# A sparse-attention indexer's score matmuls: two heads of a tile, alternating block by block

## The chip, the core and the metric

One core of a Trainium2 chip runs the whole program. Its engines work side by side and meet at semaphores: TensorE multiplies matrices and writes to PSUM, ScalarE applies functions such as relu and copies results out of PSUM, VectorE adds and compares, GpSimd copies and gathers, SyncE issues transfers. The metric is the device time of one execution in microseconds, lower is better.

## What is computed

The kernel is one step of a decoder layer: a prompt of 512 tokens and eight sequences that each get one new token, with attention over selected keys and an SSD branch in parallel, then a feed-forward network. Everything is float32. The change lies in the indexer, which scores every prompt token against every earlier key before the best 256 are selected:

```python
def index_scores(iq, iw, ik):      # 16 indexer heads of 64 channels, one shared key of 64
    s = jax.nn.relu(jnp.einsum('bthd,bsd->bths', iq, ik)) * (IDX_DIM ** -0.5)
    return jnp.einsum('bths,bth->bts', s, iw)
```

For each head the scores of tokens against keys go through a relu, are multiplied by the token's weight for that head, and are summed over the 16 heads. Four blocks of 128 tokens make the prompt. Block 0 needs no scores, since all its keys are selected; blocks 1, 2 and 3 see 256, 384 and 512 keys.

## The kernel before

The program is written by hand for each engine, with waits on semaphores; nothing is scheduled by a planner, so each engine runs its instructions in the order of the text. The stage at hand has eight tiles, a loop over k of four iterations with j = 0 and 1 in each. A tile holds two heads, since a head has 64 channels: in the tile's copy `iqslot[j]` the even head (h = 0) lies on partitions 0 to 63, the odd one (h = 1) on 64 to 127, and the keys stand in `ik2` twice, once in each half. A matmul of one head and one block b takes 64 rows of the array, its stationary operand is the head's 128 tokens of that block, and `EXT[b]` keys (256, 384, 512) stream past. The result goes to PSUM bank 1 + 3h + b, so the even head has banks 2, 3, 4 and the odd one 5, 6, 7. In the trace each float32 matmul is two MATMUL instructions, each with its LDWEIGHTS: 48 matmuls are 96 of each.

Four engines pass a tile along:

- GpSimd copies the tile's two heads into `iqslot[j]` (L1860) when the matmuls of two tiles earlier are done, and raises `iq_in_slot`.
- TensorE (L642 to L651, in `index_scores(pe)`) waits for the copy and, before each head, for `relu_done`: the three relus of the same head of the tile before, which free the three banks. Each matmul raises `idx_done`.
- ScalarE (L1169 to L1177) applies the relu from PSUM into `rl`, which has room for two heads: even head blocks 1, 2, 3, then odd head blocks 1, 2, 3. Each relu waits for `idx_done`, and the first of a head also for `idx_added`: VectorE's three additions of the same head of the tile before. Each raises `relu_done`.
- VectorE (L1502 to L1511) multiplies each by the weight column in `tok` and adds it to the scores `sc`, in ScalarE's order, and raises `idx_added`. Each addition waits for the relu and for the additions of the head before.

`relu_done` and `idx_added` start at HEAD = 4, `idx_done` at TILE = 7, so that the first waits are met at once. VectorE can't start its additions before it has prepared the decode operands (L1490 to L1499), one of which comes by a transfer.

Behind the stage TensorE's `decode_scores` (L653 to L693) waits for all 48 relus (`relu_done` at HEAD + 48). It then turns gathered decode keys and runs the next dense projections (L351, the helper `dense`) in between. VectorE goes on to mask the scores and select keys.

Of the kernel before, what the change touches and what calls it, by code (L numbers as in the profile page):

```python
# [50 lines left out]
HEAD, TILE = 4, 7  # L51
# [25 lines left out]
def build(nc, x_prompt, x_sample, cache_k, cache_v, cache_idx_k, state_ssm, state_conv, page_table,  # L77
# [5 lines left out]
    with ExitStack() as ctx:  # L83
# [5 lines left out]
        def S(name):  # L89

            if name not in sems:
                sems[name] = ctx.enter_context(nc.semaphore(name))
            return sems[name]
# [542 lines left out]
        def _(pe):  # L636
            def index_scores(pe):

                pe.wait_ge(S("vector_mark"), IK_READY)
                pe.wait_ge(S("dense_read"), 16)  # L640
                pe.wait_ge(S("tok_copied"), 3)
                with pe.Fori(0, 4) as k:  # L642
                    for j in range(2):
                        pe.wait_ge(S("iq_in_slot"), 2 * k + j + 1)
                        for h in range(2):
                            pe.wait_ge(S("relu_done"), HEAD + 12 * k + 6 * j + 3 * h - 3)
                            for b in (1, 2, 3):
                                mm = pe.matmul(ps[:, 1 + 3 * h + b, 0:EXT[b]],
                                               iqslot[j][64 * h:64 * h + 64, b * P:(b + 1) * P],
                                               ik2[64 * h:64 * h + 64, 0:EXT[b]], start=True, stop=True)  # L650
                                mm.then_inc(S("idx_done"), 1)  # L651
# [105 lines left out]
            for s in range(3):  # L757
                pe.wait_ge(w_in_slot[3 + s], 16)
                for j in range(2):
                    dense(pe, N_QKV + 2 * s + j, j, block_of(3 + s, j), xns)  # L760
            index_scores(pe)
            decode_scores(pe)
            pe.wait_ge(S("gatT_ready"), OPEN + 2 * NB)
# [354 lines left out]
        def _(act):  # L1118
# [50 lines left out]
            with act.Fori(0, 4) as k:  # L1169
                for j in range(2):  # L1170
                    for h in range(2):
                        for b in (1, 2, 3):
                            act.wait_ge(S("idx_done"), TILE + 12 * k + 6 * j + 3 * h + b)
                            if b == 1:
                                act.wait_ge(S("idx_added"), HEAD + 12 * k + 6 * j + 3 * h - 3)
                            act.activation(rl[:, h, X0[b]:X0[b] + EXT[b]], ps[:, 1 + 3 * h + b, 0:EXT[b]],
                                           ACT.Relu).then_inc(S("relu_done"), 1)  # L1177
# [813 lines left out]
```

## Time and profile before

| | us |
|---|---|
| three timed runs, median | 1763.58 |
| lowest and highest | 1763.26, 1765.01 |
| profiled execution, its span | 1790.0 |
| TensorE busy in it | 1685.6 |
| VectorE busy in it | 764.1 |
| ScalarE busy in it | 400.6 |
| the stage: first matmul to last relu | 149.6 to 186.5 |

The times of three runs are without the profiler. The profiled execution is a separate one; the longest time at hand for it is its own span, and no other time of it is given. Starts in the trace count from the span's start. A busy TensorE is not a TensorE at its peak: matmuls are pipelined and their ends are modelled. PEclk is the clock that TensorE was granted, as a share of its full 2.4 GHz; 0.50 is 1.2 GHz. A stretch with idle time on an engine costs something only where that engine is the one waited for.

### The profile page before, as it was taken

Reading aid. Unit: us, or ns where it says so; the run is one execution under the profiler, and the core shown is the slowest. Engines: PE = TensorE matmul, PEld = TensorE weight load, DVE = VectorE, ACT = ScalarE, POOL = GpSimd, SP = SyncE. Lnnn points to the kernel's source line nnn. Section 1 sums busy time; section 2 is a strip of 40 time slices with the busy share of each in tenths; the row PEclk is TensorE's granted clock in tenths of the full one; section 3 lists DMA queues with packets and bytes.
Section 4 is the critical chain, followed back from the end, with each engine's and each line's share of the span. In section 5 each row is a group of like instructions: output and inputs, shape, how many; then the busy total and the mean of one; then the engine's idle time right before and its main releaser. Section 6 shows DMA issues by size and latency. Waiting matters only on the chain. (4 is left out here: it accounts for less than half of the span.)

```text
span 1790.0 us, 21883 instructions
## 1 busy us (share of the span) xinstructions
PE 1685.6 (94%) x8411; PEld 1430.7 (80%) x8411; DVE 764.1 (43%) x1192; ACT 400.6 (22%) x855; POOL 217.7 (12%) x224
## 2 busy tenths in 40 slices
PE   6998998999999999999889799999999999999997
PEld 5886876887777778878768688888788888888886
DVE  3314886179989999898871000001120101000002
ACT  3013236224334342243320010000211111110002
POOL 1000110024122231241221500000000000000000
PEclk8998989999999999999999879899999999999997
DMA  6111122223313313221224404122212222221201
GB/s 196 47 36 48 47 66 79 72 68 83 95 54 97 97 54 96 56 72 47 78 71 139 123 1 141 48 71 83 82 48 71 83 81 70 70 65 56 92 0 48
DMA packets 153482, 131.12 MB, mean 73 GB/s; under 512 B 11410, under 2 KB 149938, under 8 KB 153410
## 3 DMA queue, kind: packets, MB, share of 16 engines
q1 hardware_dynamic: 150610, 121.93, 22.6%
q0 software_dynamic: 2816, 8.39, 1.6%
q8 instruction: 42, 0.69, 0.2%
q14 instruction: 14, 0.11, 0.0%
HBM read 117.26 MB, written 13.27 MB: 73 GB/s over the span
## 5 line engine op out<-in xcount | busy, mean ns | idle before, releaser
L351 PE MATMUL ps<-xn,ring 128*128 128x260 f32 x4160 | 945.4, 387 | 7.6 <-DVE xn L434 3.3
L351 PEld LDWEIGHTS ps<-xn,ring 128*128 128x128 f32 x4160 | 789.4, 191 | 134.2 <-issue 3.8
L351 PE MATMUL ps<-work,ring 128*128 128x260 f32 x960 | 210.7, 382 | 0.0
L351 PEld LDWEIGHTS ps<-work,ring 128*128 128x128 f32 x960 | 182.4, 190 | 28.0
L351 PE MATMUL ps<-ssm_o,ring 128*128 128x260 f32 x512 | 120.9, 399 | 2.8 <-issue 2.8
L351 PEld LDWEIGHTS ps<-ssm_o,ring 128*128 128x128 f32 x512 | 102.2, 200 | 20.4 <-issue 3.4
L1800 DVE TENSOR_TENSOR xT<-xT,work 128x520 f32<-128x520 f32 x16 | 11.2, 700 | 192.3 <-ACT work L1398 192.3
L1907 POOL TENSOR_TENSOR ring<-ring 128x512 f32<-128x512 f32 x32 | 40.5, 1265 | 331.8 <-ACT ring L1261 331.8
L1814 DVE SCALAR_TENSOR_TENSOR work<-work 128x520 f32 (+1 forms) x22 | 15.4, 700 | 145.9 <-ACT work L1413 145.9
L1596 DVE MAX8 work<-work 8x8 f32<-8x2049 f32 x32 | 72.8, 2273 | 0.6
L1601 DVE FIND_INDEX8 dix<-work 8x8 uint32<-8x2049 f32 x32 | 72.8, 2274 | 0.0
L1603 DVE MATCH_REPLACE8 work<-work 8x2049 f32<-8x2049 f32 x32 | 72.5, 2266 | 0.0
L1818 DVE TENSOR_TENSOR work<-work 128x520 f32 (+1 forms) x22 | 15.4, 700 | 130.8 <-ACT work L1417 130.8
L1635 DVE SCALAR_TENSOR_TENSOR work<-work 128x512 f32<-128x512 f32 x96 | 67.0, 769 | 7.3 <-ACT work L1271 7.3
L1734 DVE SCALAR_TENSOR_TENSOR work<-work 128x520 f32<-128x520 f32 x8 | 5.6, 700 | 136.7 <-ACT work L1351 114.5
L351 PE MATMUL ps<-uT,ring 128*128 128x260 f32 x256 | 59.6, 395 | 0.4 <-DVE uT L1784 0.4
L351 PEld LDWEIGHTS ps<-uT,ring 128*128 128x128 f32 x256 | 50.4, 198 | 8.7 <-DVE uT L1784 0.5
L1257 ACT ACTIVATE ring<-ps,work 128x128 f32<-128x128 f32 x128 | 36.5, 367 | 79.3 <-PE ps L910 79.3
L1398 ACT ACTIVATE work<-ps 128x520 f32<-128x520 f32 x16 | 9.7, 603 | 194.4 <-PE ps L351 194.4
L1231 ACT ACTIVATE work<-ps 128x520 f32<-128x520 f32 x32 | 18.2, 593 | 129.1 <-PE ps L351 129.1
L1790 DVE SCALAR_TENSOR_TENSOR work<-work 128x520 f32<-128x520 f32 x8 | 5.6, 700 | 91.8 <-ACT work L1387 91.8
L1417 ACT ACTIVATE work<-ps 128x520 f32<-128x520 f32 x22 | 13.3, 604 | 134.8 <-PE ps L351 134.8
(299 smaller groups left out, 1711.6 us busy)
## 6 DMA issues: line engine op xcount, KB each, us to landing
ring<-in_w_in SPq DMA_DIRECT2D x34, 1024.0 KB, 5.3
ring<-in_w_ffn_gate SPq DMA_DIRECT2D x11, 1024.0 KB, 5.3
ring<-in_w_ffn_up SPq DMA_DIRECT2D x11, 1024.0 KB, 5.3
ring<-in_w_in SPq DMA_DIRECT2D x16, 512.0 KB, 5.3
work<-in_state_ssm SPq DMA_DIRECT2D x16, 512.0 KB, 6.3
out<-work SPq DMA_DIRECT2D x16, 512.0 KB, 4.0
ring<-in_w_ssm_br SPq DMA_DIRECT2D x8, 1024.0 KB, 6.5
ring<-in_w_ffn_down SPq DMA_DIRECT2D x8, 1024.0 KB, 5.1
```

Of the source, the lines that this page charges most:

```text
L351: mm = pe.matmul(ps[0:m, 2 * pair + h, 0:TH], lhs[k], rhs[k][:, h * TH:(h + 1) * TH], start=(k == 0), stop=(k == len(lhs) - 1))
L1231: act.activation(two(raw[:, i, 3:T + 3]), tile_out(i % 2), ACT.Copy).then_inc(S("dense_read"), 1)
L1257: act.activation(M2[:, c % 2, r * P:(r + 1) * P], abc[:, r * P:(r + 1) * P], ACT.Relu, scale=-1.0, bias=atg[:, c, r:r + 1]).then_inc(S("E_ ...
L1417: act.activation(two(stage[:, j, :]), tile_out(j), ACT.Copy).then_inc(S("dense_read"), 1)
L1596: v.max(best, row).then_inc(S("dtop_max"), 1)
L1601: v.max_index(dix[:], best, row).then_inc(S("dtop_index"), 1)
L1603: v.match_replace(row, best, row, -3.3e38).then_inc(S("dtop_cut"), 1)
L1635: v.scalar_tensor_tensor(xc[:, i, 0:SEQ], raw[:, i, t:t + SEQ], cw[:, 5 * i + t:5 * i + t + 1], xc[:, i, 0:SEQ], ALU.mult, ALU.add).then_i ...
L1800: v.tensor_tensor(xT[:, n, :], xT[:, n, :], stage[:, n % 2, :], ALU.add).then_inc(S("res_added"), 1)
L1814: v.scalar_tensor_tensor(hs[j], gate[:, j, :], 1.0, hs[j], ALU.add, ALU.mult).then_inc(S("silu_h"), 1)
L1818: v.tensor_tensor(hs[j], hs[j], stage[:, j, :], ALU.mult).then_inc(S("hid_ready"), 1)
L1907: g.tensor_tensor(m, m, CBm[:, c:c + 1, :].broadcast_to((P, 4, P)), ALU.mult).then_inc(S("M_ready"), 1)
```

## The change

On TensorE the loop over blocks goes outside and the loop over heads inside. The order of the matmuls in a tile was even 1, even 2, even 3, odd 1, odd 2, odd 3, and becomes even 1, odd 1, even 2, odd 2, even 3, odd 3. The wait for free banks stands before each block in place of before each head: before block b, `relu_done` has to have reached b - 3 past the end of the tile before, so block 1 waits for four of its six relus, block 2 for five, block 3 for all. ScalarE keeps its order and waits for another count: `idx_done` of 1, 3, 5 for the even head's blocks and 2, 4, 6 for the odd head's, in place of 1 to 6.

```diff
@@ in index_scores(pe), TensorE
                         pe.wait_ge(S("iq_in_slot"), 2 * k + j + 1)
-                        for h in range(2):
-                            pe.wait_ge(S("relu_done"), HEAD + 12 * k + 6 * j + 3 * h - 3)
-                            for b in (1, 2, 3):
+                        for b in (1, 2, 3):
+                            pe.wait_ge(S("relu_done"), HEAD + 12 * k + 6 * j + b - 3)
+                            for h in range(2):
                                 mm = pe.matmul(ps[:, 1 + 3 * h + b, 0:EXT[b]],
@@ ScalarE's relus
                         for b in (1, 2, 3):
-                            act.wait_ge(S("idx_done"), TILE + 12 * k + 6 * j + 3 * h + b)
+                            act.wait_ge(S("idx_done"), TILE + 12 * k + 6 * j + 2 * b + h - 1)
```

On TensorE, the first of the two tiles in a loop iteration (L646 and L648; the tile named ps is PSUM, work holds the heads and the keys, 128x256 is block 1). Here the difference, the order before with - and the one after with +:

```order
 L646 REGISTER_ALU [waits iq_in_slot]
 L648 MATMUL ps<-work 128x256 [waits relu_done]
+L648 MATMUL ps<-work 128x256
+L646 REGISTER_ALU
+L648 MATMUL ps<-work 128x384 [waits relu_done]
 L648 MATMUL ps<-work 128x384
-L648 MATMUL ps<-work 128x512
 L646 REGISTER_ALU
-L648 MATMUL ps<-work 128x256 [waits relu_done]
-L648 MATMUL ps<-work 128x384
+L648 MATMUL ps<-work 128x512 [waits relu_done]
 L648 MATMUL ps<-work 128x512
```

The odd head's 256-wide matmul moves up from fourth place to second, its 384-wide one from fifth to fourth, and the even head's 384- and 512-wide ones move back to third and fifth. Three matmuls now carry a wait for relus, in place of two.

On ScalarE the relus of a tile stand in the same order before and after, even head first; only the counts that they wait for differ:

```order
L1176 ACTIVATE ssm_o<-ps 128x256 [waits idx_added]
L1173 REGISTER_ALU
L1176 ACTIVATE ssm_o<-ps 128x384 [waits idx_done]
L1173 REGISTER_ALU
L1176 ACTIVATE ssm_o<-ps 128x512 [waits idx_done]
```

What moved against TensorE: the relu of the even head's 512-wide block was third after three matmuls and is now third after five. VectorE, GpSimd and SyncE have the same instructions in the same order.

## Rows read from the trace of the kernel before

**Rows 1.** The page: span and busy time of each engine.

```profile
span 1790.0 us, 21883 instructions
...
PE 1685.6 (94%) x8411; PEld 1430.7 (80%) x8411; DVE 764.1 (43%) x1192; ACT 400.6 (22%) x855; POOL 217.7 (12%) x224
```

**Rows 2.** Busy time by stretch; columns named in its first line.

```profile
core 0: us, PE busy (x) PEld busy (x) DVE busy (x) ACT busy (x) POOL busy (x), PEclk, DMA share, GB/s
...
155.90:160.50 4.60, 0.00 (x0) 0.00 (x0) 3.77 (x7) 1.25 (x3) 0.62 (x1) 1.00 0.00 0
160.50:170.70 10.20, 10.14 (x25) 7.10 (x26) 8.97 (x16) 5.65 (x15) 0.62 (x1) 0.50 0.00 0
170.70:185.00 14.30, 14.26 (x50) 8.15 (x47) 12.91 (x22) 9.63 (x23) 2.31 (x3) 1.00 0.00 0
...
191.20:248.70 57.50, 57.47 (x334) 51.43 (x332) 49.06 (x150) 8.78 (x17) 10.27 (x12) 1.00 0.20 56
264.00:318.00 54.00, 45.20 (x274) 34.11 (x274) 35.23 (x150) 34.65 (x88) 4.50 (x7) 1.00 0.29 85
436.90:440.40 3.50, 3.50 (x11) 2.73 (x10) 3.50 (x7) 2.17 (x9) 1.59 (x4) 0.51 0.07 19
```

**Rows 3.** Groups of instructions, 146 to 188 us: busy us, mean ns, idle before.

```profile
L1509 DVE SCALAR_TENSOR_TENSOR ssm_o<-ssm_o,work 128x512 f32<-128x512 f32 x15 | 11.5, 769 | 0.2 <-ACT ssm_o L1176 0.2
...
L1176 ACT ACTIVATE ssm_o<-ps 128x512 f32<-128x512 f32 x16 | 9.6, 603 | 3.8 <-PE ps L648 3.8
...
L1176 ACT ACTIVATE ssm_o<-ps 128x256 f32<-128x256 f32 x16 | 6.1, 382 | 12.5 <-DVE ssm_o L1509 11.3 <-PE ps L648 1.2
```

**Rows 4.** TensorE in order of time: start us, length us, line, tile, count.

```profile
149.65 0.69 PE L648 MATMUL ps<-work 64*128 64x256 f32 x2 [1.04 <-issue]
...
149.65 2.74 PE L648 MATMUL ps<-work 64*128 64x256 f32 x12 [1.04 <-issue]
...
160.56 1.22 PE L648 MATMUL ps<-work 64*128 64x256 f32 x2 [4.68 <-ACT ssm_o L1176]
...
161.57 1.48 PE L648 MATMUL ps<-work 64*128 64x384 f32 x2
```

**Rows 5.** ScalarE in order of time; in brackets the idle time before, and releaser.

```profile
151.88 1.75 ACT L1176 ACTIVATE ssm_o<-ps 128x512 f32<-128x512 f32 x4 [0.37 <-PE ps L648]
...
161.20 1.25 ACT L1176 ACTIVATE ssm_o<-ps 128x256 f32<-128x256 f32 x3 [0.70 <-DVE ssm_o L1509]
163.03 0.77 ACT L1176 ACTIVATE ssm_o<-ps 128x256 f32<-128x256 f32 x2 [0.57 <-DVE ssm_o L1509]
164.80 1.25 ACT L1176 ACTIVATE ssm_o<-ps 128x512 f32<-128x512 f32 x3 [1.00 <-PE ps L648]
```

**Rows 6.** VectorE in order of time.

```profile
165.05 1.68 DVE L1509 SCALAR_TENSOR_TENSOR ssm_o<-ssm_o,work 128x256 f32<-128x256 f32 x3 [0.16 <-DVE ssm_o L1509]
166.94 2.05 DVE L1509 SCALAR_TENSOR_TENSOR ssm_o<-ssm_o,work 128x256 f32<-128x256 f32 x3 [0.21 <-DVE ssm_o L1509]
...
170.43 0.75 DVE L1509 SCALAR_TENSOR_TENSOR ssm_o<-ssm_o,work 128x512 f32<-128x512 f32 x1 [0.22 <-ACT ssm_o L1176]
171.40 2.10 DVE L1509 SCALAR_TENSOR_TENSOR ssm_o<-ssm_o,work 128x256 f32<-128x256 f32 x3 [0.21 <-DVE ssm_o L1509]
...
187.25 1.68 DVE L1509 SCALAR_TENSOR_TENSOR ssm_o<-ssm_o,work 128x256 f32<-128x256 f32 x3 [0.21 <-DVE ssm_o L1509]
```

**Rows 7.** GpSimd in order of time.

```profile
166.90 0.62 POOL L1860 COPY work<-work 128x520 f32 x1 [10.22 <-PE ps L648]
171.41 0.62 POOL L1860 COPY work<-work 128x520 f32 x1 [3.89 <-PE ps L648]
174.31 0.85 POOL L1860 COPY work<-work 128x520 f32 x1 [2.27 <-PE ps L648]
```

**Rows 8.** TensorE after the stage, in order of time.

```profile
186.60 0.45 PE L658 MATMUL ps<-work,cst 16*128 16x128 f32 x2 [1.64 <-issue]
...
189.71 4.42 PE L351 MATMUL ps<-xn,ring 128*128 128x260 f32 x16
```

## The prediction

> **What bounds the kernel now.** The profiled execution spans 1790.0 us and TensorE is busy for 94% of it [rows 1]; the three timed runs have a median of 1763.58 us (1763.26 to 1765.01). The sum below is made against the 1790.0 us of the profiled execution and its difference is carried over to the median unchanged: 0.9 us is 0.05% in either. A difference of 0.2%, 3.5 us, is about what a measurement of this kernel can tell from no change.
>
> The edit touches only the stage from 149.6 to about 189 us. I read four views of it: busy time by stretch, groups of instructions, then each engine in order of time. The reader is to see which engine's pace the stage keeps.
>
> It is VectorE's. Its additions come in threes, one head each, and consecutive heads begin 1.89 us apart (165.05, 166.94) [rows 6], so a tile of two heads takes 3.78 us. In the whole stage VectorE waited once for ScalarE's relu, for 0.2 us [rows 3]. ScalarE waited for VectorE before its 256-wide relus, 11.3 us in all [rows 3]. TensorE, which looks full (14.26 of 14.30 us busy from 170.7 to 185.0), only streams the heads as their banks come free; from 155.9 to 160.5 it did nothing, since both heads' banks were full while VectorE had just begun [rows 2]. After that idle time its granted clock was 0.50 (the 1.2 GHz level) up to 170.7, then 1.00 again [rows 2]. In that slow stretch ScalarE did wait for TensorE: 1.00 us before the relu at 164.80 [rows 5]. A store of two heads in the relu buffer and two in PSUM absorbed it, all but the 0.2 us.
>
> What follows carries any shift one to one. Decode's first matmul, at 186.60, waits for the last relu, and from 191.2 to 248.7 TensorE is busy 57.47 of 57.50 us [rows 2, 8]. So the question is when the last relu ends.
>
> **The change part by part.** The same 48 matmuls (two instructions each) with the same operands are issued, and the same 48 relus and 48 additions. Nothing on VectorE, GpSimd or SyncE moves; on ScalarE only the numbers of its waits change. TensorE gets one wait more per tile, three in place of two; a wait already satisfied costs nothing that I can find beside matmuls of 0.4 us and more, and I take 0.
>
> *Can two heads run side by side?* The edit puts matmuls that use array rows 0 to 63 next to ones that use rows 64 to 127. The trace shows that they already overlap in the old order. The first tile's 12 instructions took 2.74 us in all, from 149.65 [rows 4]; the first head alone, from the same start, had its 512-wide result only when ScalarE took it at 151.88, that is after 2.23 us [rows 5]. The second head's three blocks, as long as the first's, cannot lie behind it in the remaining 0.5 us. So pairing adds no concurrency to speak of: it gains at most that 0.5 us per tile of TensorE time, and TensorE's time isn't what bounds. The Trainium skill (TensorE: Matmul & The Clock Gate, Part 3: Packing small matmuls — row/col tiling) says otherwise for the old order: matmuls start and end in program order. By that rule the old second head could only start behind the first one's last block, a tile would need nearly twice 2.23 us, and pairing would halve it. The 2.74 us of this trace speaks against the rule for starts, and the row decides.
>
> *What the new waits cost.* Before, the first head of a tile starts when the three relus of the first head of the tile before are done. After, the first block of both heads waits for four relus of the tile before: the three of the first head and the second head's 256-wide one; blocks 2 and 3 wait for the fifth and sixth. The second head's relus wait, as they did, until VectorE has added both heads of the tile before theirs. So both heads now start together and later than the first head used to. Queued behind the waiting matmul are the tile's other five; ScalarE waits for the first, VectorE for ScalarE.
>
> How long after its start a first head is ready: at the full clock the 256-wide block after 0.69 us [rows 4], the 512-wide one after 2.23 us (above). At the low clock, from the start at 160.56: 1.22 us for the 256-wide block, 2.49 for the 384-wide one (161.57 + 1.48 = 163.05) [rows 4], and 4.24 for the 512-wide one (164.80, where ScalarE had waited for it) [rows 5]. A relu takes 0.38 us for 256 columns and 0.60 for 512 [rows 3].
>
> *At the full clock.* Let VectorE begin a first head at T. It finished the tile two before at T - 3.99; 0.09 us later the second head's relus begin, the first is done 0.38 later, and TensorE starts 0.05 behind it: T - 3.47. The 512-wide block is there at T - 1.24, its relu is done at T - 0.64, and VectorE wants it at T + 0.93 (1.68 for a head less 0.75 for its last addition [rows 6]). That is 1.57 us to spare. Cost: 0, covered by VectorE's own pace.
>
> *At the low clock.* The same count with 4.24 gives T + 1.37, 0.44 us late, every tile. If TensorE stays low for long, its own circle sets the pace: 4.24 + 0.60 + 0.38 + 0.05, less 0.03 for relus that overlap, is 5.24 us a tile against VectorE's 3.78.
>
> *Worked through.* The first tile is free of waits and the second is computed before VectorE begins, as now. VectorE ends its first two heads as now and ScalarE begins the second head's relus of the second tile at 161.20 [rows 5]. TensorE starts the third tile at 161.20 + 0.38 + 0.05 = 161.63 in place of 160.56, at the low clock. Its 512-wide block is ready at 165.87, relu done 166.47; VectorE wanted it at 165.05 + 0.93 = 165.98, so it loses 0.5 us and ends that head at 167.25. ScalarE goes on at 166.5 with the second head, so TensorE starts the fourth tile at 166.90. The clock rises at about 170.7 as now, near the end of that tile; the relu of the 512-wide block is done at about 171.55, and its addition ends at about 172.35. In the trace of before it ended at 170.43 + 0.75 = 171.18 [rows 6]. So VectorE is 1.17 us later there. The next tile starts at 172.0 at the full clock and has its block ready 0.5 us before VectorE wants it: from there on VectorE keeps its pace again.
>
> *What comes back.* Some of VectorE's heads took longer than 1.68 us, namely 2.05 and 2.10, where a GpSimd copy began at 166.90 and 171.41; a third copy is at 174.31 [rows 6, 7]. These copies are released by a tile's last matmul. After the change the first two fall at about 166.1 and 171.3, where VectorE waits for a 512-wide block, so some of their 0.37 and 0.42 us is lost in the wait. The 0.37 is inside the 1.17 already; of the 0.42 I count half or so, 0.25, as returned. Sum: 0 + 1.17 - 0.25 = +0.9 us, that is 1763.58 + 0.9 = 1764.5. If the low clock ends one tile earlier it is about +0.1 (1763.7); if one tile later, 5.24 - 3.78 = 1.46 more, +2.4 (1766.0). Between these ends I take the middle, because the trace of before had about two tiles in its slow stretch of 10.2 us [rows 2].
>
> **The rivals.** *First, the clock stays low for the rest of the stage (slower).* Place: the third to the eighth tile. TensorE then starts tiles 5.24 us apart, the eighth at 161.63 + 5 x 5.24 = 187.8; the last relu ends at 187.8 + 4.24 + 0.60 + 1.2 = 193.9 in place of about 186.5, +7.4 us: 1771.0. It decides from the point where the pauses between tiles (about 1.0 us in 5.24 when low, 1.5 in 3.8 when high) are enough to hold or bring the clock down. For it: an idle stretch of 4.6 us did. Against it: from 264 to 318 us TensorE was busy 45.20 of 54.00 us, in short pauses, at clock 1.00 [rows 2], and at the low level a tile is dense work.
>
> *Second, the alternation costs concurrency (slower).* If blocks of the two rows' halves, once interleaved, take turns, the first head's last block waits for two more blocks. Low: 4.24 + 0.9 + 1.27, so 7.4 us a tile; full clock: half of that, so 4.3. Two low tiles lose 7.2 less the 1.75 us that the store took in, five others 0.55 each: about +8 us, 1771.8. Against it: in the old order, too, blocks of both halves were in work side by side.
>
> *Third, the rule on program order holds and the 2.74 us misleads (slightly faster).* Then pairing speeds TensorE up, but what that can give back is what VectorE lost to late relus, 0.2 us [rows 3]: 1763.4. It lands on no change as well. This is the rule of the Trainium skill (TensorE: Matmul & The Clock Gate, Part 3) weighed above.
>
> *Fourth, the clock elsewhere.* Later stages show single low stretches, such as 0.51 from 436.9 to 440.4 [rows 2]; one costs at most 1.7 us. A shift of 0.9 us may add or spare one or two: 1760.5 to 1768.
>
> **How the numbers follow.** Forecast with its one-tile neighbours, 1763.7 to 1766.0: 0.78. Clock low throughout 0.05, turns 0.04, rule on order 0.04, clock elsewhere 0.09 in both directions. The first two are slower by over 0.2%, with a fifth of the last: 0.11. Faster by over 0.2% (below 1760.1) has no source inside the stage, whose only wait on TensorE is 0.2 us: 0.03, from the last case. Same: 0.86. The range from 1762.0 to 1767.5 takes in the forecast, both its neighbours, the rule's case and most of the fourth.
>
> **What would show it.** Right: TensorE idle until about 161.6 and then 12 instructions per tile in one packet with a pause behind it; relus of the 512-wide block late only while the clock is 0.50; VectorE waiting for ScalarE some 1 to 2 us in all, near 166 and 171; first additions of the last heads about 0.9 us later; the last relu at about 187.4. Wrong: a granted clock of 0.50 after 175 us (first rival), a first head needing over 3 us at clock 1.00 (second), or VectorE below 3.78 us a tile.

## The result

| | kernel before | changed kernel |
|---|---|---|
| median of 20 runs, us | 1765.25 | 1772.78 |
| lowest, us | 1763.12 | 1763.97 |
| runs under 1768.2 us: how many, mean | 11, 1764.26 | 9, 1766.17 |
| runs of 1768.2 us and more: how many, mean | 8, 1769.96 | 11, 1773.87 |

(One more run of the kernel before, of 5967 us, is no time of the kernel.) The ratio of the changed kernel to the kernel before is 1.0026, with a 95% interval of 1.0014 to 1.0038: slower by some 4.6 us (the plain means, 1766.66 and 1770.40, are 3.7 us apart). The forecast was 1764.5, with 1762.0 to 1767.5. Both kernels have two groups of runs, about 6 to 8 us apart. The median of the changed kernel lies in the upper one, that of the kernel before in the lower.

The profiled execution of the changed kernel was a run of 1773.62 us, with a span of 1771.8; its page, against [rows 1]:

```profile
span 1771.8 us, 21891 instructions
...
PE 1673.0 (94%) x8411; PEld 1416.9 (80%) x8411; DVE 764.3 (43%) x1192; ACT 401.6 (23%) x855; POOL 217.2 (12%) x224
```

Its stage by stretches, against [rows 2] (the columns are the same):

```profile
core 0: us, PE busy (x) PEld busy (x) DVE busy (x) ACT busy (x) POOL busy (x), PEclk, DMA share, GB/s
155.00:160.00 5.00, 0.00 (x0) 0.00 (x0) 4.05 (x8) 1.25 (x3) 0.18 (x1) 0.92 0.00 0
160.00:170.00 10.00, 7.95 (x24) 3.73 (x24) 8.41 (x15) 4.75 (x11) 0.62 (x1) 0.53 0.00 0
170.00:179.70 9.70, 5.85 (x36) 3.11 (x36) 8.09 (x14) 6.98 (x17) 1.89 (x3) 1.00 0.00 0
179.70:186.50 6.80, 5.67 (x16) 1.87 (x12) 6.04 (x11) 3.53 (x9) 0.00 (x0) 0.50 0.00 0
...
190.00:193.40 3.40, 3.40 (x12) 2.90 (x11) 1.46 (x6) 1.20 (x2) 2.47 (x2) 0.50 0.14 36
```

TensorE is at 0.50 from 159.2 to 169.4, as before, and a second time from 179.7 to 186.5, in the middle of the stage. Between the two, from 170.0 to 179.7 at clock 1.00, it is busy for 5.85 of 9.70 us; in the kernel before it was 14.26 of 14.30 [rows 2]. TensorE in order of time, against [rows 4]:

```profile
148.98 2.21 PE L648 MATMUL ps<-work 64*128 64x256 f32 x12 [1.04 <-issue]
152.13 2.21 PE L648 MATMUL ps<-work 64*128 64x256 f32 x12 [0.95 <-ACT ssm_o L1176]
161.10 4.21 PE L648 MATMUL ps<-work 64*128 64x256 f32 x12 [6.76 <-ACT ssm_o L1176]
166.26 3.78 PE L648 MATMUL ps<-work 64*128 64x256 f32 x12 [0.95 <-ACT ssm_o L1176]
171.00 2.21 PE L648 MATMUL ps<-work 64*128 64x256 f32 x12 [0.96 <-ACT ssm_o L1176]
174.16 2.21 PE L648 MATMUL ps<-work 64*128 64x256 f32 x12 [0.95 <-ACT ssm_o L1176]
178.30 2.86 PE L648 MATMUL ps<-work 64*128 64x256 f32 x12 [1.93 <-ACT ssm_o L1176]
182.11 4.21 PE L648 MATMUL ps<-work 64*128 64x256 f32 x12 [0.95 <-ACT ssm_o L1176]
188.20 0.45 PE L658 MATMUL ps<-work,cst 16*128 16x128 f32 x2 [1.87 <-issue]
```

Each tile is now one burst of 12 instructions, 2.21 us at the full clock and 4.21 at the low one, with a pause before it; that of 1.93 us at 178.30 stands ahead of the second fall. VectorE's waits for a relu come next, against [rows 6], in order of time, and then who waited for whom in sum (us in total, times, longest), against [rows 3]:

```profile
166.08 0.75 DVE L1509 SCALAR_TENSOR_TENSOR ssm_o<-ssm_o,work 128x512 f32<-128x512 f32 x1 [0.56 <-ACT ssm_o L1176]
...
170.82 0.75 DVE L1509 SCALAR_TENSOR_TENSOR ssm_o<-ssm_o,work 128x512 f32<-128x512 f32 x1 [0.77 <-ACT ssm_o L1176]
...
187.09 0.75 DVE L1509 SCALAR_TENSOR_TENSOR ssm_o<-ssm_o,work 128x512 f32<-128x512 f32 x1 [0.58 <-ACT ssm_o L1176]
```

```profile
PE ps L648 <- ACT ssm_o L1176: 13.5, 7, 6.8
ACT ssm_o L1176 <- PE ps L648: 9.8, 14, 1.2
...
DVE ssm_o L1509 <- ACT ssm_o L1176: 1.9, 3, 0.8
```

The first two waits (0.56 and 0.77 us) are those of the forecast, at the foretold tiles; the third, 0.58 us, belongs to the second low stretch. TensorE's first matmul behind the stage starts at 188.20, 39.22 us after the first one of the stage, in place of 186.60 - 149.65 = 36.95 [rows 4, 8]: 2.3 us.

### The profile page after: what moved, and what is told of

Same layout as the page of the kernel before. It is cut to its first block and busy times, and to the rows that moved or that the text cites. A ratio compares the mean times of both kernels' runs of the same rounds, so it can differ in the third digit from the quotient of the medians.

```text
span 1771.8 us, 21891 instructions
## 1 busy us (share of the span) xinstructions
PE 1673.0 (94%) x8411; PEld 1416.9 (80%) x8411; DVE 764.3 (43%) x1192; ACT 401.6 (23%) x855; POOL 217.2 (12%) x224
## 5 line engine op out<-in xcount | busy, mean ns | idle before, releaser
L351 PE MATMUL ps<-ssm_o,ring 128*128 128x260 f32 x512 | 117.2, 392 | 0.0
L1231 ACT ACTIVATE work<-ps 128x520 f32<-128x520 f32 x32 | 18.3, 594 | 131.9 <-PE ps L351 131.8
```

The costliest lines, as they stand in the source:

```text
L351: mm = pe.matmul(ps[0:m, 2 * pair + h, 0:TH], lhs[k], rhs[k][:, h * TH:(h + 1) * TH], start=(k == 0), stop=(k == len(lhs) - 1))
L1231: act.activation(two(raw[:, i, 3:T + 3]), tile_out(i % 2), ACT.Copy).then_inc(S("dense_read"), 1)
```

## Where the two groups of runs come from

The profiles of the first experiments showed what parts the runs. From about 1018 us TensorE computes decode logits, matmuls of 4 columns with transposes between them, for 10 us. In the profile of the changed kernel the clock falls in that stretch; the same stretch in experiment e3_delay keeps it:

```profile
1018.00:1022.80 4.80, 4.79 (x45) 1.00 0.38 109
1022.80:1036.50 13.70, 13.70 (x57) 0.50 0.07 21
```

```profile
1018.30:1028.00 9.70, 9.66 (x89) 1.00 0.28 81
```

TensorE is busy all the time in either. From 1022.8 to 1036.5 it ran at half its clock, on dense work from 1031.8 on, which costs about 7 us. The spans of all nine profiles that hold these logits unedited, the 1790.0 aside, sort by it: with that fall 1770.0 to 1773.0 us (the changed kernel, e2, e4, e7, e14), without it 1759.2 to 1764.3 (e1, e3, e13, e15). The 1790.0 of the kernel before is a third case. There TensorE first stood idle ahead of the logits:

```profile
1031.60 1.87 PE L1024 MATMUL ps<-work 128*128 128x4 f32 x8 [9.80 <-ACT work L1366]
```

The clock was then low for 30.7 us, from 1024 on, in place of 13.7: 9.80 us of idle time and half of the 17.0 us more come to 18.3 us, and this span is 18.2 us above the changed kernel's. What held ScalarE up there is not shown.

That the fall makes the groups was tested by taking it away.

**e5_spread_old** and **e6_spread_new**: the dense tile behind the logits is cut in two, and its first eight k-steps stand between the logits of the eight sequences. No work is added. e5 does so to the kernel before, e6 to the changed one.

```diff
                 if b + 1 < NB:
                     turn_keys(b + 1)
+                sbr_part(b, b + 1)
                 pe.wait_ge(S("KT_ready"), b + 1)
...
-            sbr(2, 1)
+            sbr_part(8, 16)
```

> The kernel before with one later edit: the first eight of the sixteen k-steps of the dense tile that follows the decode logits (the stretch near 1018 to 1028 us, matmuls of 4 columns) stand between the logits of the eight sequences, the other eight behind them. No work is added. In the profiles so far the granted clock fell to 0.50 in that stretch for 13.7 us in three of them, whose spans are 1770.0 to 1771.8, and did not fall in two, 1759.2 and 1762.6. Theory TWO GROUPS (that fall alone makes the upper group of times, near 1770, and everything else only a few us): the upper group vanishes, all runs lie within 6 us of each other, the mean is 2 to 4 us under the kernel before. Rival: the upper group comes from elsewhere: a third of the runs stay about 7 us over the rest.

> The changed kernel with the same later edit. Against the first run of this call it differs by the change alone. Theory SHIFT (with the late fall gone, the change costs what its stage costs): 1 to 2.5 us over that kernel in the mean, no upper group; so the 4.6 us of the change against the kernel before is 1 to 2.5 us of its stage and the rest a larger share of runs in the upper group. Rival SPREAD elsewhere: still 4 us or more apart.

Measured: e5 1761.29 to 1764.97 us, mean 1763.07; e6 1762.95 to 1767.97, mean 1766.01 (12 runs each, same chip). No run of either is in the upper group, where 5 of 23 runs of the kernel before, timed beside them, lie. Of the seven kernels with this edit here and below, one run in 84 reaches 1768.2 us (1768.38, in e12). The ratio to the kernel before is 0.9986 (0.9973 to 0.9999) for e5 and 1.0003 (0.9990 to 1.0016) for e6. TensorE in e5's logits:

```profile
1015.02 1.04 PE L351 MATMUL ps<-ssm_o,ring 128*128 128x260 f32 x4
1015.90 0.95 PE L1030 MATMUL ps<-work 128*128 128x4 f32 x8
1016.71 0.63 PE L1012 MATMUL ps<-cst,work 128*128 128x128 f32 x4
...
1014.00:1031.00 17.00, 17.00 (x127) 1.00 0.20 55
```

So the upper group is that one fall of the clock, and with it gone the change costs 2.9 us on this chip (standard error about 0.5), a little over what was expected of e6. Without the late edit the lower groups are 1.9 us apart in the first comparison (standard error about 0.5), and 0.1 us (about 1.0) on a third chip, in e15 below: a cost of 2 to 3 us is shown in two of the three comparisons, not in the third. The range of 1763 to 1765 us that three runs had shown for the kernel before hid the group that it has as well. e5 is also faster than the kernel before, by 0.14%.

## What in the stage costs 2.9 us

The stage can be followed in every profile. It has to be counted from VectorE's first addition, since the time from the first matmul to that (7.33 to 8.38 us) is set by a transfer. From there to the end of the last relu it is 28.96 us in the kernel before and 28.09 to 28.36 in the five other profiles of the old order (e3, e5, e12, e13, e14), mean 28.4; in the four of the new order 31.10, 29.73, 29.82 and 30.05 (the changed kernel, e6, e7, e15), mean 30.2. That is +1.8 us. Most of it is VectorE waiting for relus of 512-wide blocks while TensorE's clock is 0.50, two waits in each of these four and a third in the changed kernel's second low stretch. Here e6, e7 and, in the old order, e5 (us in total, times, longest):

```profile
DVE ssm_o L1515 <- ACT ssm_o L1182: 1.4, 2, 0.9
DVE ssm_o L1509 <- ACT ssm_o L1176: 1.5, 2, 1.0
DVE ssm_o L1515 <- ACT ssm_o L1182: 0.2, 1, 0.2
```

Three parts of the change were tried, each first on the bare kernels, then under e5's late edit, where a difference of 1 us can be seen.

**e1_gate_only** and **e8_spread_gate**: the old order of matmuls with the change's later wait.

```diff
-                            pe.wait_ge(S("relu_done"), HEAD + 12 * k + 6 * j + 3 * h - 3)
+                            pe.wait_ge(S("relu_done"), HEAD + 12 * k + 6 * j + 2 * h - 2)
```

> The old order of matmuls (three of the even head, three of the odd), but with the change's later gate: the even head waits for four relus of the tile before in place of three, the odd head for all six. The stage is read from its first matmul to the end of its last relu: 36.8 us before the change, 39.1 after it. Theory GATE (the later start of a tile is what costs, because at the low clock TensorE is then late for ScalarE): 38.3 to 40 us, VectorE waits over 1 us for relus, the time 0.1 to 0.3% over the kernel before. Rival ORDER (heads that alternate cost TensorE time or its clock): without alternation 36.6 to 37.4 us, VectorE waits under 0.5 us, time within 0.05%.

> The late edit (the dense tile spread among the decode logits) with the old order of matmuls and the change's later gate. Compared with the old order under the late edit, 1763.1 us in the mean, and the new order under it, 1766.0. Theory GATE: the later start alone costs it, 1765 to 1766.5. Theory PACKING (both heads in one burst of 2.2 us leave TensorE idle for 1 to 1.9 us a tile, and the clock is low for longer in and just behind the stage): near the old order, 1762.8 to 1764.2; in the profile TensorE works 3.1 us a tile with pauses up to 1.0 us, and up to 200 us it is low for at most 10.3 us.

Measured: e1 mean 1769.78 us, ratio 1.0030 (1.0011 to 1.0048), nine of its twelve runs in the upper group; e8 1764.27 us in the mean (1761.22 to 1767.18). In e1's profile the stage took 36.45 us, and TensorE's tiles look so (L648, in order of time):

```profile
167.38 3.07 PE L648 MATMUL ps<-work 64*128 64x256 f32 x12 [0.25 <-ACT ssm_o L1176]
171.46 3.07 PE L648 MATMUL ps<-work 64*128 64x256 f32 x12 [1.00 <-ACT ssm_o L1176]
175.35 3.07 PE L648 MATMUL ps<-work 64*128 64x256 f32 x12 [0.82 <-ACT ssm_o L1176]
```

With the odd head behind the even one a tile takes 3.07 us and the pauses are 0.25 to 1.00 us. No second fall inside the stage, neither in e1 nor in e8. VectorE waits 0.6 us for relus in each, and the stage is 28.8 and 28.7 us from its first addition. So neither theory of e1 came out: the later wait alone costs 0.3 to 0.4 us of the 1.8, not 1.5 or more, but in both kernels the low stretch ended with the third tile or just behind it (at 162.8 and 164.6), so the wait met a low clock in one tile in place of two.

**e2_relus_too** and **e9_spread_relus**: the change's order, and ScalarE's relus alternate too (the counts that VectorE waits for change with it), so that block b waits for 2b relus of the tile before.

```diff
-                            pe.wait_ge(S("relu_done"), HEAD + 12 * k + 6 * j + b - 3)
+                            pe.wait_ge(S("relu_done"), HEAD + 12 * k + 6 * j + 2 * b - 6)
...
-                    for h in range(2):
-                        for b in (1, 2, 3):
+                    for b in (1, 2, 3):
+                        for h in range(2):
                             act.wait_ge(S("idx_done"), TILE + 12 * k + 6 * j + 2 * b + h - 1)
```

> The change's order of matmuls, and ScalarE's relus alternate in the same order (VectorE's additions stay as they were), so that block b of a tile waits for only 2b relus of the tile before: the gate comes earlier than in either kernel. GATE: the stage takes 36.5 to 37.4 us and VectorE waits under 0.5 us for relus, at either clock. ORDER: 38 to 40 us as in the changed kernel.

> The late edit with the new order and relus that alternate in the same order, so that a tile's blocks have an earlier gate than in either kernel, while each tile stays a burst of about 2.5 to 3 us at the full clock. GATE: as the old order, 1762.8 to 1763.8. PACKING: part of the cost remains, 1764 to 1765.5, with a low stretch of 6.8 us right behind the stage in place of 3.4.

Measured: e2 stage 36.75 us, ratio 1.0029 (1.0013 to 1.0045), ten of twelve runs in the upper group; e9 1764.20 us in the mean (1762.12 to 1765.60). The stage is back at its old length, 28.44 and 28.45 us from VectorE's first addition, as GATE expected of e2, although the heads alternate. The clock left its low stretch after 6.8 us here too: alternation as such doesn't keep it low. The low stretch behind the stage was 6.8 us long in both.

**e4_filler**, **e10_spread_old_fill**, **e11_spread_new_fill**: extra matmuls of 512 columns into an unused bank fill TensorE's pauses. Their results are used by nothing. e4 has seven between the second and third tile of the new order; e10 five there in the old order; e11 six there and one behind each tile of the new order.

```diff
+                for _ in range(6):
+                    pe.matmul(ps[:, 1, 0:512], xn[:, 0, 0:P], xn[:, 0, 0:512], start=True, stop=True)
```

> The changed kernel with seven extra matmuls of 512 columns into an unused PSUM bank between the second and the third tile, where TensorE is idle for 6.8 us. GATE: the clock stays at 1.00 there, each tile takes TensorE 2.2 us, VectorE waits for no relu, and the stage takes 36.6 to 37.2 us. ORDER: the stage stays over 38 us though the clock is high. If pauses of about 1 us between the later tiles alone bring the clock down, a stretch at 0.50 appears after 170 us all the same.

> The late edit with the old order, and five extra matmuls of 512 columns into an unused bank between the second and third tile, where TensorE is idle for 4.5 us. If a low clock costs the old order next to nothing in this stage (VectorE waited for 0.2 us), the time stays within 0.5 us of 1763.1 although the stretch at 0.50 near 160 us is gone.

> The late edit with the new order, six such matmuls between the second and third tile and one behind each tile, so that TensorE has no pause over 1.3 us in the stage. PACKING: no stretch at 0.50 between 150 and 187 us and none of 6.8 us behind it, VectorE waits for no relu, and the mean is 1762.5 to 1764, as for the old order. GATE: with the clock high the gate has 1.6 us to spare, so the same; ORDER as such (concurrency lost by alternation): still 1766.

e4 (mean 1770.15 us, ratio 1.0025, 1.0009 to 1.0042, eight of twelve runs in the upper group) kept the clock at 1.00 through the stretch that had been idle, and lost it later. Its TensorE by stretches, and the last tiles:

```profile
160.00:170.00 10.00, 6.08 (x36) 1.00 0.00 0
170.00:177.80 7.80, 3.99 (x26) 1.00 0.00 0
177.80:184.60 6.80, 5.85 (x18) 0.50 0.00 0
...
168.33 2.21 PE L648 MATMUL ps<-work 64*128 64x256 f32 x12 [1.94 <-ACT ssm_o L1181]
172.40 2.21 PE L648 MATMUL ps<-work 64*128 64x256 f32 x12 [1.87 <-ACT ssm_o L1181]
176.55 2.99 PE L648 MATMUL ps<-work 64*128 64x256 f32 x12 [1.94 <-ACT ssm_o L1181]
180.49 4.21 PE L648 MATMUL ps<-work 64*128 64x256 f32 x12 [0.95 <-ACT ssm_o L1181]
```

Here no low clock came first and none of the forecast's late tiles: bursts of 2.21 us with pauses of 1.87 to 1.94, busy 6.08 of 10.00 us, and at 177.8 the clock fell. The stage took 38.66 us, 30.46 from VectorE's first addition. This is the place where the forecast's "at the full clock: cost 0" breaks: the new order is done early, so its pauses are longer, and a clock that was high was lost among them. With one filler behind each tile (e11, the first four rows) the pauses between tiles are under 1 us, and the clock stays high from start to end of the stage, as in e10 (the last row):

```profile
149.00:187.00 38.00, 31.77 (x134) 13.79 (x135) 29.21 (x52) 20.83 (x48) 3.81 (x6) 1.00 0.09 29
...
169.78 2.21 PE L648 MATMUL ps<-work 64*128 64x256 f32 x12 [0.88 <-ACT ssm_o L1188]
171.91 1.12 PE L652 MATMUL ps<-xn 128*128 128x512 f32 x2
173.86 2.21 PE L648 MATMUL ps<-work 64*128 64x256 f32 x12 [0.82 <-ACT ssm_o L1188]
```

```profile
147.50:184.00 36.50, 34.16 (x108) 18.16 (x108) 27.73 (x52) 20.19 (x48) 3.91 (x6) 1.00 0.09 30
```

e10 took 1763.11 us in the mean and e11 1763.14 (same chip, 12 runs each, standard errors 0.3 and 0.4). VectorE waits for no relu in either. So with the clock kept high no cost of the new order shows in the time, within about 1 us either way, and the later gate costs nothing at the full clock. The traces say a little more. VectorE's additions, from the first to the last (length, busy time, clock), e11 and then e10:

```profile
157.47:188.76 31.29, 28.25 (x48) 0.98 0.00 0
155.65:186.10 30.45, 27.39 (x48) 0.97 0.00 0
```

The clock is below 1.00 only behind the last relu, from 187.5 and 184.4 on. e11 is 0.8 us longer: in it four of VectorE's heads take 2.03 or 2.04 us in place of 1.68, each with one of GpSimd's copies of 0.6 us beside it, in e10 four take 1.73 to 1.93. The last matmul of a tile releases the copy, so the end of a tile's matmuls sets where it falls. The unedited new order doesn't show this (VectorE busy 27.66 to 27.77 us, the old order 27.48 to 28.13).

That the whole price of the change goes through the clock is therefore shown for the waits inside the stage, and not for the time as a whole. No new order without fillers was timed beside e10 and e11, and the price of 2.9 us comes from another chip, where the lower group of the kernel before stood 0.6 us higher; the rival that the change costs little on this chip, as in e15, is untested. e8 (the later wait, no alternation) is 1.2 us above e10, with a standard error of 0.7, and e9 (alternation, an earlier wait) 1.1 us, with 0.4: the first is within the noise, the second isn't.

**e7_new_again** and **e15_new_timed**: the changed kernel twice more.

> The changed kernel once more, for a second profile of the stage. If a fall of the clock in mid-stage belongs to the change (as at 179.7 in its first profile and at 177.8 in the one with the filler), a stretch at 0.50 begins between 170 and 186 us again, and the stage takes over 38 us; if not, it takes 37 to 37.8 us with one stretch at 0.50 only.

> The changed kernel once more, timed beside the kernel before on this chip. If the change raises the share, over half of its runs lie at 1768.2 us or more while fewer of the kernel before do, and the mean is 3.5 to 5.5 us above; CHIP: equal shares, and only the 2 to 3 us of the stage between the groups.

The stage took 37.87 us in e7 and 37.37 in e15, 38.11 in e6, with no second fall in its midst, though each has the same pause of 1.9 us ahead of the seventh tile: that fall is one execution's, not the change's rule. Against the unedited old order the three have something else in common, the end. TensorE by stretches in e7, and the same place in e5:

```profile
160.50:170.70 10.20, 7.79 (x24) 0.50 0.00 0
170.70:187.80 17.10, 9.24 (x51) 1.00 0.00 0
187.80:194.60 6.80, 6.38 (x34) 0.50 0.24 57
```

```profile
160.10:166.90 6.80, 6.68 (x16) 0.50 0.00 0
166.90:187.30 20.40, 18.34 (x79) 1.00 0.00 0
187.40:190.80 3.40, 3.40 (x13) 0.50 0.23 64
```

In e6, e7 and e15 the new order is low for 6.8 us right behind the stage, where the old one (here and in the kernel before, 187.8 to 191.2) is low for 3.4; 3.4 us more at half the clock delay dense work by up to 1.7 us. It goes with the pause of TensorE ahead of decode's first matmul (L658): 2.50 us in these three and 2.71 in e2 and e9, all low for 6.8 us; 1.44 to 1.88 in the kernel before, the changed kernel, e4, e5, e8, e10 and e11, all low for 3.4, and in e1, which isn't low at all there. In e3, e12, e13 and e14 it is 1.6, but ScalarE's copies (next section) add a second pause of 1.2 to 3.8 us, and they are low for 6.8. This is a pattern over the profiles; no run changed that pause alone in the new order.

At the front of the stage the new order has the low clock for two tiles (10.2 us, in e6 13.7 with the idle time before), while the old order left it after 6.8 us in e3, e5, e12, e13 and e14; only the profile on which the forecast rested had 10.2. Why the new order keeps it for longer isn't settled, since e2 and e9 don't.

## Is the upper group more frequent with the change?

e15 was timed beside the kernel before: 4 of 12 runs at 1768.2 us and more against 14 of 29, ratio 1.0000 (0.9979 to 1.0020). Its upper group is 2.9 us above that of the kernel before, its lower one 0.1, and spread from 1760.04 to 1767.21. In the first comparison it had been 11 of 20 against 8 of 19. The kernel before itself had 8 of 35, 5 of 23, 10 of 35, 11 of 17 and 14 of 29 on five other chips. On the chip of the 8 of 35 all four edited kernels, e1 to e4, had 8 to 10 of 12. Three delays behind the stage asked whether a mere shift changes the share:

**e3_delay**, **e12_spread_delay**, **e13_delay_20**, **e14_delay_5**: ten, ten, twenty and five extra ScalarE copies behind the last relu of the old order; e12 has the late edit too. Their results are used by nothing.

```diff
+            for i in range(10):
+                act.activation(kvtok[:, i // 4, (i % 4) * P:(i % 4 + 1) * P], ps[:, 0, 0:P], ACT.Copy)
```

> The kernel before, with ten extra ScalarE copies of 128 columns behind the stage's last relu, so that the decode scores start about 2 us later and nothing within the stage changes. Theory SHIFT (all that is behind the stage moves one to one): +2.0 to +2.5 us in the mean of the timed runs, 0.11 to 0.14%. Rival SPREAD (a shift moves the later work against the windows in which the clock falls, and brings more than itself): +3.5 to +6 us, near the 4.6 us that the change showed.

> The old order under the late edit (1763.1 us in the mean) with the delay of ten ScalarE copies behind the stage, which moved TensorE's next waiting matmul by 1.66 us (a wait of 2.08 in place of 0.42 us). Theory ONE TO ONE (with the late fall of the clock gone, a shift behind the stage costs itself): +1.3 to +2.2 us, 1764.4 to 1765.3, and no run over 1768. Theory MORE (each shift also costs clock on its way through the later stages): +3 us or more, as the change does under the late edit (+2.9).

> The kernel before with twice the delay, twenty copies, about 3.3 us behind the stage. On the share of runs in the upper group (1768.2 us and more): the kernel before had 8 of 35 beside the ten-copy delay's 8 of 12. Theory ANY SHIFT (any displacement raises it): 7 of 12 or more, mean +6 us or more over the kernel before. [...] Theory CHIP (the share goes with the chip and the hour, not with the kernel): as the kernel before in the same call.

> The kernel before with half the delay, five copies, about 0.8 us. ANY SHIFT: between 4 and 8 of 12 in the upper group. [...] CHIP: as the kernel before in the same call, mean +0.8 us.

| | delay, us | upper group | kernel before, beside it | ratio (interval) |
|---|---|---|---|---|
| e14 | 0.8 | 6 of 12 | 14 of 29 | 0.9999 (0.9980 to 1.0018) |
| e3 | 1.7 | 8 of 12 | 8 of 35 | 1.0027 (1.0005 to 1.0049) |
| e13 | 3.4 | 3 of 12 | 14 of 29 | 1.0012 (0.9996 to 1.0029) |
| e12, late edit | 1.7 | 1 of 12 (1768.38) | 11 of 17 | 0.9992 (0.9980 to 1.0004) |

The delay is what TensorE waited for ScalarE ahead of L668 (1.2, 2.1 and 3.8 us) less the 0.42 of the kernel before. No simple rule holds: the share rises with a delay of 1.7 us, doesn't with 0.8 and falls, if anything, with 3.4, and the kernel before differs as much between chips. e3's mean is 5.4 us above that of the kernel before, in SPREAD's range and not in SHIFT's. e13's 3 of 12 speaks against ANY SHIFT, which asked for 7 or more; e14's 6 fits that theory and CHIP alike. Whether the share goes with the chip or with the size of the shift, twelve runs each don't decide. So the upper group isn't shown to be more frequent with the change, and the 4.6 us of the first comparison can't be expected of every chip.

What a delay costs by itself is read from the lower groups: e13's is 3.2 us above that of the kernel before for a shift of 3.4, e3's only 0.4 for 1.7 (four runs; its upper group is 3.2 above), e14's 0.3 for 0.8, with an error of 1.2. e12 is 1.6 us above it, where e5 was 0.5 below: 2.2 us for a shift of 1.7, with an error of about 1.

## Why the prediction was wrong, point by point

The step that put the time outside the range is *the clock elsewhere*: the prediction priced one low stretch in a later stage at 1.7 us at most, and one place, near 1018 us, has one of 13.7 us that comes or stays away, worth about 7 us. The term of the sum that was mis-sized is the stage's 1.17 - 0.25 = +0.9 us: it measured +1.8 in the mean of the profiles.

- **VectorE sets the stage's pace, the heads overlapped already.** Right. A tile takes 2.21 us at the full clock, so the rival that the heads take turns is out, and so is the one on strict order, which expected a small gain. The Trainium skill (TensorE: Matmul & The Clock Gate, Part 3: Packing small matmuls — row/col tiling) has matmuls start and end in program order. For the starts the traces don't bear that out: in e1's tile that starts at 167.38, head behind head, the odd head's first matmul starts at 168.26 and the even head's 512-wide one, which stands before it in the program, at 168.57. The prediction's "nearly twice 2.23 us" asked more of the rule than it says, since it lets the second head start once the first one's last matmul has started.
- **The later start of a tile at the low clock.** Right in mechanism, and it is what the stage costs: waits of 0.56 and 0.77 us at the two foretold tiles, the third tile's start at 161.10 with a first head ready 4.24 us later (relu at 165.34). In e7 they are 0.56 and 0.96, in e15 0.55 and 1.20. e7's stage is 37.87 - 36.85 = 1.0 us longer than that of the kernel before, where 0.9 was foretold.
- **The profile of before taken as typical.** This is where +0.9 turned into +1.8. Of the six profiles of the old order the forecast rested on the longest: 28.96 us from VectorE's first addition to the last relu, against 28.3 in the mean of the other five. It alone had 10.2 us of low clock; VectorE waited 0.2 us for a relu, and its additions beside GpSimd's copies were some 0.4 us slower (busy 28.13 us against 27.48 to 27.75). "Two tiles at the low clock" was right for the new order and one too many for the old. The forecast's own upper neighbour (+2.4) is nearer to the +1.8 than its middle.
- **"At the full clock: cost 0"** held for the waits and missed the pauses. VectorE waits for no relu at clock 1.00 in e6, e7, e15 or e11. That TensorE's finished work turns into pauses, among which the clock can fall, was left to the first rival, with 0.05. Its sign, a clock of 0.50 after 175 us, came: one stretch of 6.8 us inside the stage in two profiles of five (179.7, and 177.8 with e4's filler), with one more late relu each (0.58 and 0.7 us), and in the other three a longer one behind the stage. Against it the prediction held the stretch from 264 to 318 us, busy 45.20 of 54.00 [rows 2]; the new stage is busy 5.85 of 9.70, well below that row, so the row was no evidence.
- **"The clock elsewhere": one or two stretches, 1760.5 to 1768, chance 0.09.** Failed, as said above. 11 of 20 runs of the changed kernel lie in the upper group, and so does its median. The range rested on three runs that all lay in the lower group.
- **Carried one to one.** e13's lower group (3.2 us for 3.4) agrees, e3's (0.4 for 1.7) doesn't, e12 is too blurred to tell. Neither shown nor refuted.

With the stage as measured the sum is 1763.6 (the lower group of the kernel before on e6's chip) + 1.8 = 1765.4, and e6, without the late fall, has 1766.0. Against e5 it is 2.9 us higher. About 1.1 us of that lie outside the stage; the longer low stretch behind it (up to 1.7 us) is a candidate, argued from the profiles and not tested. The lower group's mean is 1.7 us above the forecast and inside its range; that the median is 8.3 us above it is the late fall, whose share differs between chips for the same kernel.

## What to carry to other kernels

Where another engine sets the pace, packing TensorE's work into shorter bursts won nothing here, and can lose the clock: look at the pauses that the packing leaves, and at what stands behind them. Before reading a range from a few runs, ask whether the runs form groups; a stretch of tiny matmuls in the trace, in which the clock may or may not fall, is a candidate, and dense work that has to be done anyway can be spread into it (0.14% here). To compare two kernels to 1 us, remove such a switch from both first.

## What was not expected of the hardware

- The clock fell while TensorE was busy 4.79 of 4.80 us, with matmuls of 4 columns and transposes (1022.8 in the changed kernel), and did not in the same work in e3 (9.66 of 9.70 us, clock 1.00).
- It fell in a regular sequence of bursts of 2.21 us and pauses of 1.9 us after four such tiles (e4, 177.8), and held where a filler of 1.12 us behind each tile left pauses under 1 us (e11).
- The same program's share of runs in the upper group went from 5 of 23 to 11 of 17 between chips (three of the 11 lie within 0.1 us of the border of 1768.2).
- VectorE's three additions of a head took 2.03 us in place of 1.68 with a GpSimd copy of 0.6 us beside them (e11).
